# A feed-forward stage of seven-product matrix multiplies: partial results copied bank to bank, row sums moved from GpSimd to VectorE

## What was changed

- ScalarE no longer copies P1 and dP1 to SBUF: it copies them from their banks to the banks of the second product (`seed_up`, `seed_down`), on which P2 and dP2 then accumulate. The sum C11 that VectorE made becomes a copy by ScalarE (`upper_left`); the `row_sums` for "11" go away. dP1 and its copy span 270 or 262 columns.
- The other two additions of `row_sums` move from GpSimd to VectorE (`row_sum_of`).
- The order of products in a busy cycle becomes P1, P3 (prev), P2, P4 (prev), dP1, P6, dP6, dP2, dP7, dP5, P5, dP4, dP3, P7. The orders on VectorE and ScalarE, buffers and the points at which weight tiles are free change with it.
- Of the six sums of normed rows of a layer (128 x 2160 or 2096 elements each, bf16) GpSimd makes three, each after two weight-tile loads at the start of the feed-forward part.
- The load of weight tile 8 (w_in, in the first mixer) and those behind it wait for the row copies of the first two channel groups.

The core of the diff (declarations and a few waits left out):

```diff
@@ -376,10 +377,9 @@
-        up_row = lambda l, j, a: Hf(U0_O if a == 0 else U1_O if j % 2 else U0_O + 4 * WQMAX, 4 * wq(l))
+        up_row = lambda l, j, a: Hf((U2_O if j % 2 else U0_O) if a == 0 else U1_O if j % 2 else U0_O + 4 * WQMAX, 4 * wq(l))
...
-        snap2 = lambda l, j: Hf(S2_O + j % 2 * 2 * WQMAX, 2 * wq(l)).rearrange("p (c w) -> p c w", c=2)
-        snap1 = lambda l: Hf(S1_O, 2 * wq(l)).rearrange("p (c w) -> p c w", c=2)
+        snap2 = lambda l: Hf(SN2_O, 2 * wq(l)).rearrange("p (c w) -> p c w", c=2)
...
@@ -733,6 +733,10 @@
+            def pair_for_scalar(name, i):
+                pair_before[name] = [old for old in banks.take_pair(name, i) if old is not None]
+                return ps_t[:, i:i + 2, :]
...
@@ -754,29 +758,32 @@
+                    B[j] = pair_for_scalar((l, "B", j), 2)
...
                 def P7(j):
...
-                    p.wait_ge(*v_wsum.at(l, j, 4))
+                    p.wait_ge(*v_wsum.at(l, j, 3))
...
-                    filled.note("w", ws[j][0])
...
                 def P6(j):
-                    p.wait_ge(*a_quad.at(l, "snap1", j))
+                    p.wait_ge(*a_quad.at(l, "B", j))
...
+                    p.wait_ge(*g_sum.at(l, "T", 2, 0))
...
                 def P2(j):
-                    B[j] = pair_of_banks((l, "B", j), 2 if down_pair(j) is None else (0, 4, 6)[(turn[0] + 1) % 3])
-                    quarter(l, j, "P2", B[j], wb_t[:, ws[j][0] % NWB, 1024:2048], lambda c: x_quad(l, 8, c, 0), True)
+                    p.wait_ge(*a_quad.at(l, "B", j))
+                    quarter(l, j, "P2", B[j], wb_t[:, ws[j][0] % NWB, 1024:2048], lambda c: x_quad(l, 8, c, 0), False)
...
                 def P5(j):
...
+                    p.wait_ge(*v_wsum.at(l, j, 4))
...
+                    filled.note("w", ws[j][0])
...
@@ -800,23 +808,24 @@
                     if prev is not None:
                         P3(prev)
                     if part:
+                        P2(cur)
+                        P4(prev)
                         part["dP1"]()
+                        P6(cur)
+                        part["dP6"]()
+                        part["dP2"]()
+                        part["dP7"]()
+                        part["dP5"]()
+                        P5(cur)
+                        part["dP4"]()
+                        part["dP3"]()
+                        P7(cur)
+                        continue
+                    if prev is not None:
+                        P4(prev)
                     if cur is not None:
                         P6(cur)
-                    if part:
-                        part["dP2"]()
-                        part["dP6"]()
-                    if prev is not None:
-                        P4(prev)
-                    if part:
-                        part["dP7"]()
-                        part["dP5"]()
-                    if cur is not None:
                         P2(cur)
-                    if part:
-                        part["dP4"]()
-                        part["dP3"]()
-                    if cur is not None:
                         P5(cur)
                         P7(cur)
@@ -836,21 +845,27 @@
                 def dP1():
...
+                    p.wait_ge(*v_dt.at(l, q, 3, 3))
...
-                    product("dP1", at["D"], w(0), d_x(l, q, 0, 4, 0), True)
+                    at["Y"] = pair_for_scalar((l, "Y", j), (0, 4, 6)[turn[0] % 3])
+                    lo, x = fb(l, 0)[0], CT[l][:, FST[q] % 16:FST[q] % 16 + 4, :]
+                    for c in range(2):
+                        for k in range(4):
+                            ins = e.matmul(at["D"][:, c, 0:wq(l)], lhsT=w(0)[:, 128 * k:128 * k + 128], rhs=x[:, k, lo + 2 * c * n:lo + 2 * c * n + wq(l)], start=k == 0, stop=k == 3)
+                    ins.then_inc(*filled.up(l, "dP1", j))
...
                 def dP2():
-                    at["Y"] = pair_of_banks((l, "Y", j), (0, 4, 6)[turn[0] % 3])
-                    product("dP2", at["Y"], w(1), d_x(l, q, 4, 4, 0), True)
+                    p.wait_ge(*a_quad.at(l, "Y", j))
+                    product("dP2", at["Y"], w(1), d_x(l, q, 4, 4, 0), False)
...
                 def dP6():
-                    p.wait_ge(*a_quad.at(l, "d1", j))
+                    p.wait_ge(*a_quad.at(l, "Y", j))
...
                 def dP7():
-                    at["Z"] = pair_of_banks((l, "Z", j), (0, 4, 6)[turn[0] % 3])
+                    at["Z"] = pair_of_banks((l, "Z", j), (0, 4, 6)[(turn[0] + 1) % 3])
...
@@ -864,12 +879,12 @@
-                    filled.note("w", wdn[j])
...
                 def dP3():
...
+                    filled.note("w", wdn[j])
...
@@ -1126,17 +1141,33 @@
             def copied_quad(l, name, j, out, bank):
...
-            def snap_1(l, j):
+            def pair_free(*name):
+                for old in pair_before.get(name, []):
+                    a.wait_ge(*banks.free(old, signals))
+            def seed_up(l, j):
...
-                if j - 1 >= PLAIN:
-                    a.wait_ge(*v_quad.at(l, "C11", j - 1))
-                copied_quad(l, "snap1", j, snap1(l), banks_of(l, "A", j))
+                pair_free(l, "B", j)
+                copied_quad(l, "B", j, banks_of(l, "B", j), banks_of(l, "A", j))
+            def seed_down(l, j):
+                a.wait_ge(*filled.at(l, "dP1", j))
+                pair_free(l, "Y", j)
+                i = banks.of((l, "Y", j, 0))
+                copied_quad(l, "Y", j, ps_t[:, i:i + 2, 0:wd(l)], ps_t[:, 2:4, 0:wd(l)])
+            def upper_left(l, j):
+                a.wait_ge(*filled.at(l, "P2", j))
+                if j - 2 >= PLAIN:
+                    a.wait_ge(*v_tap.at(l, j - 2, 0, "state"))
+                copied_quad(l, "C11", j, quad(l, j, 0, 0), banks_of(l, "B", j))
+                quad_freed(l, "B", j, a_quad)
...
             def snap_2(l, j):
...
-                if j - 2 >= PLAIN:
-                    a.wait_ge(*v_quad.at(l, "C21", j - 2))
-                copied_quad(l, "snap2", j, snap2(l, j), banks_of(l, "A", j))
+                if j - 1 >= PLAIN:
+                    a.wait_ge(*v_quad.at(l, "C21", j - 1))
+                copied_quad(l, "snap2", j, snap2(l), banks_of(l, "A", j))
...
@@ -1145,22 +1176,22 @@
             def snap_d(l, i, j):
-                a.wait_ge(*filled.at(l, {1: "dP1", 2: "dP6", 3: "dP5"}[i], j))
+                a.wait_ge(*filled.at(l, {2: "dP6", 3: "dP5"}[i], j))
...
-                    a.wait_ge(*g_row.at(l, i, j - 1))
+                    a.wait_ge(*v_down.at(l, f"row d{i}", j - 1))
...
             def upper(l, j):
...
-                if j - 1 >= PLAIN:
-                    a.wait_ge(*v_tap.at(l, j - 1, 0, "state"))
+                if j - 2 >= PLAIN:
+                    a.wait_ge(*v_tap.at(l, j - 2, 0, "state"))
...
             def tap_row(l, j, i):
...
-                    a.wait_ge(*v_quad.at(l, "C11", j))
+                    a.wait_ge(*a_quad.at(l, "C11", j))
...
@@ -1184,24 +1215,27 @@
                 silu(l, *behind)
                 spilled(a, l)
                 for cur, prev, older in cycles():
-                    if cur is not None:
-                        snap_1(l, cur)
+                    busy = cur is not None and down_pair(cur) is not None
                     if older is not None:
                         silu_row(l, older)
+                    if cur is not None:
+                        seed_up(l, cur)
                     if prev is not None:
                         upper(l, prev)
                         tap_row(l, prev, 0)
-                    busy = cur is not None and down_pair(cur) is not None
                     if busy:
-                        snap_d(l, 1, cur)
-                    if cur is not None:
+                        upper_left(l, cur)
+                        seed_down(l, cur)
+                    if cur is not None and not busy:
                         snap_2(l, cur)
-                    if busy:
-                        snap_d(l, 2, cur)
                     if prev is not None:
                         tap_row(l, prev, 1)
                     if busy:
+                        snap_2(l, cur)
+                        snap_d(l, 2, cur)
                         snap_d(l, 3, cur)
+                    elif cur is not None:
+                        upper_left(l, cur)
                     if cur is not None:
                         snap_4(l, cur)
                     else:
@@ -1479,10 +1513,23 @@
+                if name == "21":
+                    v.wait_ge(*v_down.at(l, "row d2", j))
...
+            def row_sum_of(l, i, j):
+                q, m = down_pair(j)
+                r = slot_of[q, m + 1]
+                part = d_row(l, r, i == 3)
+                if i == 2:
+                    v.wait_ge(*s_in[r].at(l, q, m + 1))
+                else:
+                    v.wait_ge(*v_down.at(l, "22", j))
+                v.wait_ge(*a_quad.at(l, f"d{i}", j))
```

(96 more changed lines are left out.)

## The computation

```python
    hn = rmsnorm(h, norm_ffn)
    up = hn @ w_up                                             # (B, S, 2*D_FF)
    upc, new_ffn = causal_dwconv(st_ffn, up, ffn_conv)
    h = h + (jax.nn.silu(upc[..., :D_FF]) * upc[..., D_FF:]) @ w_down
```

## Where the time went without the edit

| | before |
|---|---|
| time, median of 3 runs | 3110.89 us |
| profiled execution: time; span of its slowest core | 3114.12; 3112.6 us |
| busy over the span: TensorE, VectorE, ScalarE, GpSimd | 2881.1, 2242.5, 1067.6, 770.9 us |
| 550 to 1400 us (layer 1's loop of seven products): TensorE, VectorE, ScalarE, GpSimd busy, of 850 us | 768.16, 727.98, 288.44, 200.67 us |
| the same stretch: granted TensorE clock, DMA busy share | 0.97, 0.68 |
| 2150 to 2950 us (layer 2's loop): TensorE, VectorE busy, of 800 us | 720.66, 672.83 us |
| the same stretch: granted clock, DMA share | 0.97, 0.74 |
| chain that ended last, shares of the span | PE 64%, DVE 21%, issue 9%, DMA 3%, ACT 1% |

### One profiled run, no edit

One profiled execution on the slowest core, in us unless ns is written; L12 is line 12 of the kernel. 1 busy time (PEld: TensorE's weight loads), 2 busy tenths in 40 slices (PEclk: granted clock), 3 DMA queues, 4 the chain that ended last, 5 costly groups with the idle time before them and its releaser, 6 DMA issues.

```text
span 3112.6 us, 61951 instructions; the slowest of 8 cores (3096.0 to 3112.6 us)
## 1 busy us (share of the span) xinstructions
PE 2881.1 (93%) x22571; PEld 2135.2 (69%) x22571; DVE 2242.5 (72%) x3367; ACT 1067.6 (34%) x1720; POOL 770.9 (25%) x943
## 2 busy tenths in 40 slices
PE   7899999988988989999999999999888888899997
PEld 4566666877767767776666666677777777778664
DVE  3475448988889898865554752778888888888556
ACT  4132123433233333335541412233333333333465
POOL 0130240022222222225311303301222222222531
PEclk9999999999999999999999999999999999999998
DMA  8634766477667676776355449645767677777843
GB/s 199 142 75 86 111 152 122 81 171 170 152 165 177 154 185 157 178 166 137 57 106 124 73 78 172 145 77 112 175 155 184 157 177 159 162 177 163 182 75 117
DMA packets 180887, 436.50 MB, mean 140 GB/s; under 512 B 41328, under 2 KB 76912, under 8 KB 180592
## 3 DMA queue, kind: packets, MB, share of 16 engines
q0 software_dynamic: 70016, 213.48, 41.9%
q1 hardware_dynamic: 105552, 212.10, 20.6%
q10 hardware_dynamic: 5024, 6.98, 0.8%
HBM read 535.62 MB, written 102.48 MB: 205 GB/s over the span
## 4 chain that ended last, share of the span: by engine, by line
PE 64%; DVE 21%; issue 9%; DMA 3%; ACT 1%; DVEq 1%; SPq 0%; POOL 0%; ACTq 0%; POOLq 0%
PE ps L507 29%; PE ps L739 20%; DVE h L1594 9%; PE ps L833 8%; PE ps L702 6%; DVE h L1625 3%; PE ps L608 2%; DMA h<-hspill 1%; DVE h L1482 1%; DVE xb L1524 1%; DMA h<-xT 1%; DVE h L1500 1%; DVE h L1517 1%; DVE xa L1524 1%; DVE xb L1642 1%
## 5 line engine op out<-in xcount | busy, mean ns | idle before, releaser
L507 PE MATMUL ps<-xa,wb 128*128 128x364 bf16 (+7 forms) x3264 | 513.0, 317 | 22.5 <-DMA wb<-w_in 15.1
L507 PE MATMUL ps<-xb,wb 128*128 128x364 bf16 (+6 forms) x3264 | 497.6, 312 | 1.3 <-DVE xb L1642 1.0
L739 PE MATMUL ps<-U,h 128*128 128x270 bf16 (+1 forms) x2624 | 358.6, 292 | 129.4 <-DVE h L1594 122.1
L1127 ACT ACTIVATE h<-ps 128x540 f32<-128x540 f32 (+1 forms) x328 | 201.1, 613 | 769.3 <-PE ps L739 769.3
L507 PEld LDWEIGHTS ps<-xa,wb 128*128 128x128 bf16 x3264 | 318.5, 98 | 205.6 <-issue 31.1
L1625 DVE SCALAR_TENSOR_TENSOR h<-h,cstt 128x1056 f32<-128x1056 f32 (+1 forms) x328 | 425.6, 1298 | 15.0 <-ACT h L1170 6.4
L507 PEld LDWEIGHTS ps<-xb,wb 128*128 128x128 bf16 x3264 | 318.1, 98 | 170.9 <-issue 4.3
L739 PEld LDWEIGHTS ps<-U,h 128*128 128x128 bf16 x2624 | 264.6, 102 | 201.9 <-issue 145.9
L1170 ACT ACTIVATE h<-h,cstt 128x1072 f32<-128x1072 f32 (+1 forms) x164 | 192.8, 1175 | 258.9 <-DVE h L1603 251.3
L1594 DVE TENSOR_TENSOR h<-wb 128x1024 bf16<-128x1024 bf16 x82 | 276.0, 3366 | 0.0
L1850 POOL DMA_DIRECT2D wb<-w_up x176 | 96.3, 547 | 712.8 <-PE ps L739 618.9
(11 more groups left out here) (195 smaller groups left out, 4142.2 us busy)
## 6 DMA issues: line engine op xcount, KB each, us to landing
wb<-w_up POOLq DMA_DIRECT2D x176, 512.0 KB, 7.5
wb<-w_in POOLq DMA_DIRECT2D x68, 512.0 KB, 6.4
h<-hspill SPq DMA_DIRECT2D x64, 536.0 KB, 7.1
hspill<-h SPq DMA_DIRECT2D x64, 536.0 KB, 7.5
h<-hspill SPq DMA_DIRECT2D x64, 520.0 KB, 6.5
hspill<-h SPq DMA_DIRECT2D x64, 520.0 KB, 6.3
wb<-w_down POOLq DMA_DIRECT2D x64, 512.0 KB, 6.2
wb<-w_out POOLq DMA_DIRECT2D x32, 512.0 KB, 9.3
```

What stands on the lines that cost most here:

```text
L507: ins = e.matmul(out, lhsT=lhs(k), rhs=rhs(k), start=first and k == ks[0], stop=key is not None and k == ks[-1])
L739: ins = e.matmul(out[:, c, 0:wq(l)], lhsT=lhs[:, 128 * k:128 * k + 128], rhs=rhs(c)[:, k, :], start=first and k == 0, stop=k == 7, skip_gr ...
L1127: e.activation(out=out, in_=bank, func=AF.Identity).then_inc(*a_quad.up(l, name, j))
```

## Measured

Faster: a run takes 6.9% less time than it did.

The changed kernel takes 2898.47 us against 3112.42 us for the kernel before (medians of four runs each, one more of the kernel before than above). One run of the four was slow in each kernel (3388.54 and 3472.72 us); over the others the ratio is 0.9314, with a 95% interval of 0.9292 to 0.9335.

A forecast was written before the change was run, and what follows sets the result against it. VectorE paced the 64 busy cycles and TensorE would become the limit: 64 x 3.05 = 195 us less, against 5 to 10 us of GpSimd stalls and a few us either way from held loads; 2920 us, range 2870 to 2990.

The forecast's parts named there:

- The cause it named: Busy cycles: GpSimd's three row sums (3.88 us) stretch VectorE's first weight sum to 4.91 us; without them 0.69.
- TensorE became the limit: Busy cycle after the change: TensorE's products need 19.5 us, more than VectorE's work, so TensorE sets the pace.
- VectorE's work in a cycle: Busy cycle: falls from about 21 to about 17.5 us, with the stall and C11 gone and two row sums added.
- the cycle after the change: Busy cycle: 20.2 us instead of 23.25, some short waits staying on staged sums and ScalarE's copies before P5 and dP5.
- The forecast of 3.05 us a cycle, 195 us: Saving over the 64 busy cycles: 64 x 3.05 = 195 us less.
- GpSimd's new sums of normed rows: Start of each loop: GpSimd's three sums stall VectorE in the same way and may cost 5 to 10 us.
- The held load: First mixer's w_in loads: holding them moves the start by a few us either way.
- The later place of P6: Busy cycle: P6 comes 8 us behind its cycle's start, so that the weight sums are ready.
- The way to the other side: Busy cycles: DMA queues and new copy and staged-sum waits hold 23.2 us, plus stalls: 3130 us; slower given 0.02.

## Review

### Why the prediction was right, and where it was off

**The cause it named is the cause.** It said that GpSimd's three row sums (`row_sums`, additions of copied partial results to rows of h) stretch VectorE's first weight sum (`weight_sums`) from about 0.7 to 4.91 us once a cycle, that P6, the product on the second weight sum, then waits 2 us and that the products behind it run slowly. With nothing changed but these sums made by VectorE, the kernel took 2900.6 us against 3114.8, as fast to 2 us as with the full change (2898.5). That is the main cause of the 6.9%: VectorE's weight sum, 0.68 us in place of 4.91, no longer holds TensorE, whose waits in the loops (160 us) and slow-clock time (busy time down 63.7 us) went away.

**TensorE became the limit, as forecast.** Its fourteen products of a busy cycle (seven, and seven of half length) were to take 19.5 us undisturbed; the cycle takes 19.37 in the first layer and 18.81 in the second, where rows are shorter. VectorE's work in a cycle was put at 21 us before and 17.5 after; the traces have 19.9 and 16.1 us, so it lies further below TensorE's than forecast.

**The term that was mis-sized is the cycle after the change.** It was put at 20.2 us, with short waits left on the staged sums (VectorE's additions of TensorE's results to rows of h) and on ScalarE's copies of partial results. In the 64 cycles no such wait was left, and 0.6 us of others. The forecast of 3.05 us a cycle, 195 us, was 3.57 and 3.64 us in fact, 231 us in 64 cycles, even though the average cycle before was 22.9 and 22.5 us and not the 23.25 us read from one. Against these 36 us more, 17 us were lost outside the cycles (231 less the 214 gained), where the forecast left 4. The two together moved the time from the forecast 2920 to 2898 us.

**GpSimd's new sums of normed rows**, three at the start of each loop, were to cost 5 to 10 us. With them back on VectorE the kernel takes 2888.6 us: they cost 9.9 us, the largest part found of what the change gives back. **The held load** of weight tiles in the first mixer was put at a few us either way; without the hold the kernel takes 2902.2 us, so it gains 3.7 us.

**What the prediction did not see is that there were two ways out of the collision, and that the change takes both.** The collision is that of GpSimd's row sums with VectorE's weight sum in the same microseconds. The prediction gave the credit to the sums having left GpSimd, and some to P6 coming later. With everything as changed but the two row sums that are left still on GpSimd the time is 2898.2 us: the cost lay in *when* GpSimd made the sums, which was set by a load ahead of them in its queue and by the moment a weight tile was freed. The change frees it after P5; freed after P7 as before, in the new order and with two sums on GpSimd, the kernel takes 2988.1 us. In the old order, the same three sums made one place earlier in GpSimd's queue give 2956.8 us. The later place of P6 does not suffice: P6 itself no longer waits there, but dP5, a product of the down-projection, waits for ScalarE's copy, 49.4 us in all. What that order buys alone is not shown, as the kernel of 2988.1 us differs from the kernel before also in the number of row sums (two for three) and in the C11 sum.

**The rest of the change is worth little.** With the sums of normed rows out of the comparison, the whole change takes 2888.6 us and the row sums moved alone 2900.6 us. The 12 us between them are the held load (3.7 us), the new order, ScalarE's copies from bank to bank and the lighter C11 together; the last three were not tried apart.

**The way to the other side did not come about.** It had the DMA queues and new waits on copies and staged sums holding the cycle at 23.2 us. The DMA engines went from a busy share of 0.69 to 0.84 (650 to 1200 us), and a w_up tile lands in 8.8 us in place of 7.5, but in the loops TensorE waited for no load and no staged sum, and for one of ScalarE's copies once, 1.2 us at the second loop's start. How much shorter the cycle could be before the DMA engines limit it was not tried.

The Trainium skill (SBUF — State Buffer, Who interferes with whom) states that a VectorE instruction with two SBUF inputs contends with a GpSimd instruction that reads SBUF, and that the loser is blocked, not slowed. The traces agree: the stretched instructions (0.68 to 4.91, 1.27 to 4.72, 0.17 to 1.28 us) all have both inputs in SBUF, and two sums with one input in PSUM kept their 0.72 us beside two sums of GpSimd.

### What to carry to other kernels

Where an instruction of VectorE takes several times its usual length, look at GpSimd's rows in the same microseconds before trusting its price: a helper's work on GpSimd can cost the engine it relieves more than it saves. The stall can be removed by moving the work or by moving its time, and the time may hang on something unrelated, such as the release of a buffer for which a load ahead in the same queue waits. When either of two parts of a change suffices, undoing one alone shows nothing; both have to be undone to see what they buy.

### What was unexpected of the hardware

- One VectorE sum stood still through three GpSimd sums in a row (4.91 us, GpSimd busy for 3.88), although it is recorded as starting 0.47 us before them; GpSimd's spans are rough, so that order may not be exact. With scalar_tensor_tensor in the same place the two engines seemed to take turns: VectorE's took 2.31 us in place of 1.31, and GpSimd's pair 3.64 in place of 2.61.
- A wait of the same 2 us of TensorE was followed by a granted clock of 0.64 in one cycle and of 1.00 in the next.
